# A fused decoder step on one core: the down bias as one product ahead of the expert loop, gate and up bias products issued together

## The chip, the cores and the metric

The kernel runs on one core of one Trainium2 chip. The metric is the device time of that core in microseconds (us); smaller is better. The core has five engines with queues of their own: PE (TensorE, matrix products; PEld is its loading of stationary operands), DVE (VectorE), ACT (ScalarE), POOL (GpSimd) and SP (SyncE, which here only issues transfers), and sixteen DMA engines that carry out the transfers of all queues. Engines meet only at semaphores.

## The reference

One inference step of a hybrid layer: a gated delta rule and a forgetting attention, merged, and then a mixture of experts. Only the last part is touched here. It works on 280 tokens (272 prompt rows, 8 sample rows), 32 experts, 4 chosen per token, all in float32:

```
logits = h @ w_router + b_router
top_val, top_idx = lax.top_k(logits, TOP_K)
top_w = jax.nn.softmax(top_val, axis=-1)
...
gate = jnp.minimum(xi @ w_gate[e] + b_gate[e], SWIGLU_LIMIT)
up = jnp.clip(xi @ w_up[e] + b_up[e], -SWIGLU_LIMIT, SWIGLU_LIMIT)
return ((up + 1.0) * gate * jax.nn.sigmoid(SWIGLU_ALPHA * gate)) @ w_down[e] + b_down[e]
...
return jax.ops.segment_sum(y[dest] * w_s[:, None], tok_s, num_segments=n_tok)
```

So each token gets the sum over its four experts of weight times (product plus b_down of that expert). The share of b_down in this is a product of the tokens' 32 weights (zero for experts not chosen) with the 32 x 1024 matrix b_down.

## The kernel before, in words

The kernel is a row of blocks. The first ones (up to some 600 us) compute the mixers; the block before the last computes the router, the four weights `w4` of each token, and for each expert a list of its tokens. The block at line 1568 is the expert loop, and the last block reads the experts' rows back from DRAM (`y_dram`), multiplies them by `w4` and adds them to the residual rows `xr`.

The loop runs one turn per expert, 32 turns here, with at most 64 token slots in a turn. Each engine has its own copy of the loop (`Fori`) and they meet at semaphores. A turn is:

- POOL gathers the turn's 64 rows of h into `xg` (an indirect DMA, line 1592), asked for during the turn before.
- PE waits for `xg`, puts the gate bias into bank 0 (`bias`, line 1629: a one-row product, ones times the bias row, for each 512-column half), transposes `xg` (line 1656), forms the next list (line 1625), then the gate product into bank 0, the up bias and the up product into bank 1, four transposes of the activated hidden state (line 1666), the down bias and the down product into bank 3. A product is eight k-steps of two 512-column halves; the halves go to output partitions 0 to 63 and 64 to 127. Each of its matmuls stands as two instructions in the trace, so a product is 32 instructions (line 1645).
- DVE and ACT clear the banks between the products; POOL scatters the turn's result `ysb` to `y_dram` (line 1608).

The weights `wg`, `wu` and `wd` have one buffer each (4 MB), loaded in halves of 2 MB. SP's loop (lines 1575 to 1583) sets the order of the transfers. For gate, then up, then down it waits until the first half was used (PE's fourth k-step, `gate0_used` and so on), issues the next expert's bias row of 4 KB into `brow`, issues the first half, waits until the product is finished (`gate_full`), and issues the second half. All of these go through one queue. The weights of turn 0 are loaded before the loop.

Of the kernel before, what the change touches and what calls it, by code (L numbers as in the profile page):

```python
# [14 lines left out]
ALU = mybir.AluOpType  # L15
ACT = mybir.ActivationFunctionType
AX = mybir.AxisListType

P = 128
D = 1024  # L20
# [75 lines left out]
def build(nc, i, o, ctx, stop):  # L96
    S = Sems(nc)

    def sb(name, shape, dt=F32, c=ctx):
        return c.enter_context(nc.sbuf_tensor(name, shape, dt))  # L100
# [35 lines left out]
    code = sb("code", [P, 3, NEXP])  # L136
    dest = sb("dest", [P, 3, NEXP, 2])
    hi64 = sb("hi64", [P, 1])
    cnt_i = sb("cnt_i", [P, 1], I32)
    ring = wg[:, :, :].rearrange("p k (s n) -> p s k n", s=2)  # L140
    qB = wu[:, 0:4, :].rearrange("p k (a n) -> p (k a) n", a=2)
# [1176 lines left out]
    lg = sb("lg", [P, 3, NEXP], c=blk3)  # L1318
    m8 = sb("m8", [P, 3, 8], c=blk3)
    ix8 = sb("ix8", [P, 3, 8], U32, c=blk3)  # L1320
    idf = sb("idf", [P, 3, TOPK], c=blk3)
    oh4 = sb("oh4", [P, 3, TOPK, NEXP], c=blk3)
    wsum = sb("wsum", [P, 3], c=blk3)
    rank = sb("rank", [P, 3, NEXP], c=blk3)
# [20 lines left out]
    with nc.Block() as block:  # L1345
# [97 lines left out]
        def _(dve):  # L1443
# [63 lines left out]
                me.step(nc.vector.max_index(ix8[:, t], m8[:, t], lg[:, t]))  # L1507
            tt(w4[:, :, :], m8[:, :, 0:TOPK], m8[:, :, 0:1].to_broadcast([P, 3, TOPK]), ALU.subtract).then_inc(S["w4_arg"], 1)
            me.settle()
            me.link(cp(idf[:, :, :], ix8[:, :, 0:TOPK]))  # L1510
            me.link(ts(idf[:, 2], idf[:, 2], valid[:, :], None, ALU.mult))
            for t in range(3):
                me.step(tt(oh4[:, t], spread(iota64[:, 0:NEXP], 1, TOPK), spread(idf[:, t], 2, NEXP), ALU.is_equal))
            me.settle()
            me.link(red(mask[:, :, :], oh4[:, :, :, :].rearrange("p t k e -> p t e k"), AX.X, ALU.add))
            ts(mask[:, 2], mask[:, 2], valid[:, :], None, ALU.mult).then_inc(S["mask"], 1)
# [41 lines left out]
    u1 = sb("u1", [P, 512], c=blk4)  # L1558
    hT2 = sb("hT2", [P, 4, P], c=blk4)
    ysb = sb("ysb", [P, 512], c=blk4)  # L1560
    brow = sb("brow", [1, 3, D], c=blk4)
    B = {"gate": brow[:, 0], "up": brow[:, 1], "down": brow[:, 2]}

    def turns(eng):

        return eng.value_load(cnt_i[0:1, 0:1], min_val=1, max_val=MAXPASS) * NEXP

    with nc.Block() as block:

        @block.sync  # L1570
        def _(sp):

            for name in ("gate", "up", "down"):
                sp.dma_start(B[name], i["b_" + name][0, 0:1, :]).then_inc(S[f"{name}_b_in"], 16)
            with sp.Fori(0, turns(sp) - 1) as turn:
                for name in ("gate", "up", "down"):

                    e = (turn + 1) % NEXP
                    sp.wait_ge(S[f"{name}0_used"], turn + 1)
                    sp.dma_start(B[name], i["b_" + name][0, bass.ds(e, 1), :]).then_inc(S[f"{name}_b_in"], 16)  # L1580
                    load_half(sp, name, e, 0)
                    sp.wait_ge(S[f"{name}_full"], turn + 1)
                    load_half(sp, name, e, 1)
# [31 lines left out]
        @block.tensor  # L1615
        def _(pe):
            mm, tr = nc.tensor.matmul, nc.tensor.transpose

            def lists(k, e):

                pe.wait_ge(S["oh"], k + 1)
                pe.wait_ge(S["idn"], k)
                for t in range(3):
                    n = TILE[t]
                    last = mm(bank[7][:, 0:2], oh[0:n, t].rearrange("p a s -> p (a s)"), dest[0:n, t, bass.ds(e, 1), :],
                              start=t == 0, stop=t == 2)
                last.then_inc(S["idx_full"], 1)

            def bias(turn, name, b):

                pe.wait_ge(S[f"{name}_b_in"], (turn + 1) * 16)
                for a in range(2):
                    mm(bank[b][64 * a:64 * a + 64, :], ones[0:1, 0:SLOTS], B[name][:, 512 * a:512 * a + 512], start=True, stop=False)  # L1637

            def product(turn, name, b, lhs):

                for k in range(KT):
                    if k % 4 == 0:
                        pe.wait_ge(S[f"{name}{k // 4}_in"], (turn + 1) * 16)
                    for a in range(2):
                        last = mm(bank[b][64 * a:64 * a + 64, :], lhs(k), W[name][:, k, 512 * a:512 * a + 512],  # L1645
                                  start=False, stop=k == KT - 1)
                    if k == 3:
                        last.then_inc(S[f"{name}0_used"], 1)
                last.then_inc(S[f"{name}_full"], 1)

            lists(0, 0)
            with pe.Fori(0, turns(pe)) as turn:
                pe.wait_ge(S["xg_in"], (turn + 1) * 16)
                bias(turn, "gate", 0)
                for k in range(KT):
                    last = tr(bank[6][:, SLOTS * k:SLOTS * k + SLOTS], xg[:, :].rearrange("s (p k) -> s k p", k=KT)[:, k],  # L1656
                              ident[0:SLOTS, 0:SLOTS])
                last.then_inc(S["xgT_full"], 1)
                lists(turn + 1, (turn + 1) % NEXP)
                pe.wait_ge(S["xT"], turn + 1)  # L1660
                product(turn, "gate", 0, lambda k: xT[:, k])
                bias(turn, "up", 1)
                product(turn, "up", 1, lambda k: xT[:, k])
                pe.wait_ge(S["h_act"], turn + 1)
                for t in range(4):
                    last = tr(bank[2][:, P * t:P * t + P], u1[:, :].rearrange("p (c t) -> p t c", t=4)[:, t], ident[:, :])  # L1666
                last.then_inc(S["hT_full"], 1)
                bias(turn, "down", 3)
                pe.wait_ge(S["hT2"], turn + 1)
                product(turn, "down", 3, lambda k: hT2[:, k % 4, 64 * (k // 4):64 * (k // 4) + 64])  # L1670

# [13 lines left out]
        def _(dve):  # L1685
# [117 lines left out]
```

## Time and profile before

| | us |
|---|---|
| three runs | 1674.18, 1674.60, 1676.86 |
| median | 1674.6 |
| span of the profiled execution, first to last instruction | 1682.7 |
| expert block, from its first bias transfer to the read-back | 617.1 to 1656.0 |
| read-back and sum, to the end | 1656.0 to 1682.7 |

For the profiled execution nothing beyond its span is given, and this stands 8.1 us above the median of the three runs. The profile page shows the engines' busy shares in forty slices; PE is busy 87% of the span, DVE 25%, ACT 10%, POOL 11%. TensorE's granted clock is given as a share of its full 2.4 GHz, so 0.50 is 1.2 GHz. The time of the expert block is read best turn by turn, from one copy of `xT` (line 1714, once a turn) to the next, and the state of the DMA engines from the share and the GB/s in the same windows. A share of 0.06 there is the work of one DMA engine of the sixteen.

### The profile page before, as it was taken

What the parts mean: (1) busy time and instruction counts of PE and PEld (TensorE: products, weight loads), DVE (VectorE), ACT (ScalarE), POOL (GpSimd) and SP (SyncE); (2) the same over time, 40 slices, a digit from 0 to 9 for tenths busy, and PEclk for the clock granted to TensorE, in tenths of its full rate; (3) what the DMA queues carried; (4) which work ended last, traced back from release to release, by engine and by line L of the source; (5) the groups of instructions that cost most, each with busy time, mean ns of one, the idle gap of its engine ahead of it and who ended that gap; (6) DMA issues with size and microseconds to landing.
All of it is one profiled execution on the core that took longest, in us unless ns stands there. A gap on an engine that the chain in (4) does not pass through costs nothing. (4 is left out here: it accounts for less than half of the span.)

```text
span 1682.7 us, 17214 instructions
## 1 busy us (share of the span) xinstructions
PE 1470.9 (87%) x6405; PEld 681.5 (41%) x6405; DVE 421.0 (25%) x875; ACT 166.7 (10%) x366; POOL 186.1 (11%) x163
## 2 busy tenths in 40 slices
PE   6999697999988969998998988998998899899891
PEld 5567486855625443333332322332332233233230
DVE  1157647532332231111111111111111111111113
ACT  1132313111000000000000000000000000000000
POOL 0043364300020000000000000000000000000000
PEclk9999797955578969999899999899899889989986
DMA  8435462100088328999999999999999999999964
GB/s 234 158 114 189 131 246 101 51 1 0 21 267 320 139 111 360 418 405 416 416 408 417 417 405 412 416 412 404 418 418 409 417 412 403 412 407 415 407 250 141
DMA packets 76615, 500.55 MB, mean 297 GB/s; under 512 B 11783, under 2 KB 16391, under 8 KB 51974
## 3 DMA queue, kind: packets, MB, share of 16 engines
q1 hardware_dynamic: 58678, 454.40, 67.7%
q0 software_dynamic: 7872, 25.70, 4.5%
q10 hardware_dynamic: 10032, 20.02, 3.4%
q8 instruction: 20, 0.33, 0.1%
q14 instruction: 13, 0.11, 0.0%
HBM read 485.82 MB, written 14.36 MB: 297 GB/s over the span
## 5 line engine op out<-in xcount | busy, mean ns | idle before, releaser
L1645 PE MATMUL bank<-wu,xT 128*64 128x512 f32 x1024 | 247.0, 633 | 40.2 <-DMA wu<-in_w_up 40.2
L1645 PE MATMUL bank<-wd,hT 128*64 128x512 f32 x1024 | 267.6, 683 | 0.0
L1645 PE MATMUL bank<-wg,xT 128*64 128x512 f32 x1024 | 239.0, 621 | 0.0
L481 PE MATMUL bank<-hT,wg 128*128 128x280 f32 x640 | 161.2, 412 | 0.1
L1645 PEld LDWEIGHTS bank<-wu,xT 128*64 128x64 f32 x1024 | 73.1, 145 | 212.4 <-issue 146.6
L1645 PEld LDWEIGHTS bank<-wd,hT 128*64 128x64 f32 x1024 | 79.8, 155 | 188.5 <-issue 156.7
L481 PEld LDWEIGHTS bank<-hT,wg 128*128 128x128 f32 x640 | 125.2, 197 | 34.6 <-issue 3.5
L1608 POOL DMA_INDIRECT y_dram<-ysb,idy x32 | 32.1, 1003 | 912.8 <-ACT ysb L1682 912.8
L1645 PEld LDWEIGHTS bank<-wg,xT 128*64 128x64 f32 x1024 | 73.3, 143 | 138.2 <-issue 134.3
L1637 PE MATMUL bank<-brow,ones 1*64 1x512 f32 x384 | 106.9, 633 | 4.7 <-DMA xg<-h_dram,idx 4.7
L1714 DVE COPY xT<-bank 128x512 f32<-128x512 f32 x32 | 22.1, 692 | 352.1 <-PE bank L1656 352.1
L315 POOL TENSOR_TENSOR wd<-wd,wu 128x2048 f32<-128x2048 f32 x16 | 73.5, 4619 | 153.9 <-ACT wu L348 88.0
L1723 DVE TENSOR_SCALAR u<-bank 128x512 f32<-128x512 f32 x32 | 22.1, 692 | 251.1 <-PE bank L1645 251.1
L1718 DVE TENSOR_SCALAR g<-bank 128x512 f32<-128x512 f32 x32 | 22.1, 692 | 229.5 <-PE bank L1645 229.5
L1666 PE MATMUL bank<-ident,u 128*128 128x128 f32 x128 | 24.0, 310 | 48.7 <-DVE u L1726 48.7
L1677 ACT ACTIVATE sig<-g 128x512 f32<-128x512 f32 x32 | 20.2, 632 | 338.9 <-DVE g L1718 338.9
L1679 ACT ACTIVATE hT<-bank 128x512 f32<-128x512 f32 x32 | 19.1, 597 | 346.5 <-PE bank L1666 346.5
L1666 PEld LDWEIGHTS bank<-ident,u 128*128 128x128 f32 x128 | 17.9, 209 | 76.9 <-DVE u L1726 76.9
L1592 POOL DMA_INDIRECT xg<-h_dram,idx x33 | 30.4, 922 | 152.8 <-DVE idx L1701 152.8
L1682 ACT ACTIVATE ysb<-bank 128x512 f32<-128x512 f32 x32 | 19.1, 597 | 284.3 <-PE bank L1645 284.3
L1070 PE MATMUL bank<-wd,wg 128*64 128x512 f32 x128 | 37.5, 728 | 7.8 <-DMA wd<-in_cache_v 7.8
L1637 PEld LDWEIGHTS bank<-brow,ones 1*64 1x64 f32 x384 | 18.6, 130 | 59.8 <-issue 51.1
(400 smaller groups left out, 1288.1 us busy)
## 6 DMA issues: line engine op xcount, KB each, us to landing
wu<-in_w_up SPq DMA_DIRECT2D x64, 2048.0 KB
wg<-in_w_gate SPq DMA_DIRECT2D x64, 2048.0 KB, 23.5
wd<-in_w_down SPq DMA_DIRECT2D x64, 2048.0 KB, 25.4
wg<-in_w_in ACTq DMA_DIRECT2D x9, 2048.0 KB, 9.9
wd<-in_cache_k SPq DMA_DIRECT2D x64, 256.0 KB, 3.5
wd<-in_cache_v SPq DMA_DIRECT2D x32, 256.0 KB, 4.5
wd<-in_cache_v POOLq DMA_DIRECT2D x32, 256.0 KB, 3.8
wg<-in_w_in SPq DMA_DIRECT2D x2, 2048.0 KB, 11.0
```

Of the source, the lines that this page charges most:

```text
L315: nc.gpsimd.tensor_tensor(kc[:, n % 4], kc[:, n % 4], q, ALU.mult).then_inc(S["kprod"], 1)
L481: last = mm(ps(b, P, T), w[:, k, P * c:P * c + P], hT[:, k], start=k == 0, stop=k == 7)
L1070: last = mm(bank[6][64 * a:64 * a + 64, :], stage[b % 2][:, 64 * n:64 * n + 64], kc[:, slot, n % 4], start=b == 0 and n < 2, stop=b == NS ...
L1592: nc.gpsimd.indirect_dma_start(out=xg[:, :], out_offset=None, in_=h_dram, in_offset=bass.IndirectOffsetOnAxis(ap=idx[0:SLOTS, 0:1], axis=0 ...
L1608: nc.gpsimd.indirect_dma_start(out=y_dram.rearrange("r h n -> (r h) n"), out_offset=bass.IndirectOffsetOnAxis(ap=idy[:, 0:1], axis=0), in_ ...
L1637: mm(bank[b][64 * a:64 * a + 64, :], ones[0:1, 0:SLOTS], B[name][:, 512 * a:512 * a + 512], start=True, stop=False)
L1645: last = mm(bank[b][64 * a:64 * a + 64, :], lhs(k), W[name][:, k, 512 * a:512 * a + 512], start=False, stop=k == KT - 1)
L1666: last = tr(bank[2][:, P * t:P * t + P], u1[:, :].rearrange("p (c t) -> p t c", t=4)[:, t], ident[:, :])
L1677: nc.scalar.activation(sig[:, :], g1[:, :], ACT.Sigmoid, scale=1.702).then_inc(S["sig"], 1)
L1714: cp(xT[:, :, :], ps(6, P, KT, SLOTS)).then_inc(S["xT"], 1)
L1718: ts(g1[:, :], ps(0, P, 512), 7.0, None, ALU.min).then_inc(S["gate_evac"], 1)
L1723: ts(u1[:, :], ps(1, P, 512), -7.0, 7.0, ALU.max, ALU.min).then_inc(S["up_evac"], 1)
```

## The change

The down bias leaves the loop. Ahead of it, DVE spreads the weights `w4` over the 32 experts (`wex`, built like the masks of the block before: compare, multiply, reduce), PE transposes them (`weT`, 32 x 296), six products of `weT` with `bdn` (the whole b_down, one transfer of 32 rows) fill banks 0 to 5, and DVE adds them to the residual `xr`. PE enters the loop after these adds. The down product starts its bank itself.

The gate and up bias products of a turn are issued together at the head of the turn, alternating between the two. The up row now lies in partition 32, so the two use different row groups of the array. PE waits for both bias rows and only then for `xg`. The index tile `idf` becomes `idf4` and lives longer. Scatter and read-back stay as they are.

```diff
-    brow = sb("brow", [1, 3, D], c=blk4)
-    B = {"gate": brow[:, 0], "up": brow[:, 1], "down": brow[:, 2]}
+    brow = sb("brow", [33, D], c=blk4)
+    B = {"gate": brow[0:1, :], "up": brow[32:33, :]}
+    bdn = sb("bdn", [NEXP, D], c=blk4)
...
-            for name in ("gate", "up", "down"):
+            sp.dma_start(bdn[:, :], i["b_down"][0]).then_inc(S["bdn_in"], 16)
+            for name in ("gate", "up"):
                 sp.dma_start(B[name], i["b_" + name][0, 0:1, :]).then_inc(S[f"{name}_b_in"], 16)
...
-                    sp.dma_start(B[name], i["b_" + name][0, bass.ds(e, 1), :]).then_inc(S[f"{name}_b_in"], 16)
+                    if name != "down":
+                        sp.dma_start(B[name], i["b_" + name][0, bass.ds(e, 1), :]).then_inc(S[f"{name}_b_in"], 16)
...
-            def bias(turn, name, b):
-                pe.wait_ge(S[f"{name}_b_in"], (turn + 1) * 16)
+            def biases(turn):
+                pe.wait_ge(S["gate_b_in"], (turn + 1) * 16)
+                pe.wait_ge(S["up_b_in"], (turn + 1) * 16)
                 for a in range(2):
-                    mm(bank[b][64 * a:64 * a + 64, :], ones[0:1, 0:SLOTS], B[name][:, 512 * a:512 * a + 512], start=True, stop=False)
+                    c = slice(512 * a, 512 * a + 512)
+                    mm(bank[0][64 * a:64 * a + 64, :], ones[0:1, 0:SLOTS], B["gate"][:, c], start=True, stop=False)
+                    mm(bank[1][64 * a:64 * a + 64, :], ones[32:33, 0:SLOTS], B["up"][:, c], start=True, stop=False)
...
             lists(0, 0)
+            pe.wait_ge(S["wex"], 1)
+            for t in range(3):
+                n = TILE[t]
+                last = tr(bank[6][0:NEXP, P * t:P * t + n], wex[0:n, t], ident[0:n, 0:n])
+            last.then_inc(S["weT_full"], 1)
+            pe.wait_ge(S["weT"], 1)
+            pe.wait_ge(S["bdn_in"], 16)
+            for t in range(3):
+                for a in range(2):
+                    last = mm(bank[EARLY[t][a]][0:TILE[t], :], weT[:, P * t:P * t + TILE[t]], bdn[:, 512 * a:512 * a + 512],
+                              start=True, stop=True)
+            last.then_inc(S["bd_full"], 1)
+            pe.wait_ge(S["bd_added"], 1)
             with pe.Fori(0, turns(pe)) as turn:
+                biases(turn)
                 pe.wait_ge(S["xg_in"], (turn + 1) * 16)
-                bias(turn, "gate", 0)
...
             rows()
+            for t in range(3):
+                tt(ohw[:, t], spread(iota64[:, 0:NEXP], 1, TOPK), spread(idf4[:, t], 2, NEXP), ALU.is_equal).then_inc(S["ohw"], 1)
+            for t in range(3):
+                tt(ohw[:, t], ohw[:, t], spread(w4[:, t], 2, NEXP), ALU.mult).then_inc(S["ohw"], 1)
+            nc.vector.tensor_reduce(wex[:, :, :], ohw[:, :, :, :].rearrange("p t k e -> p t e k"), AX.X, ALU.add).then_inc(S["wex"], 1)
+            dve.wait_ge(S["weT_full"], 1)
+            cp(weT[:, :], bank[6][0:NEXP, 0:2 * P + 40]).then_inc(S["weT"], 1)
             onehot(1, 1)
+            dve.wait_ge(S["bd_full"], 1)
+            for t in range(3):
+                for a in range(2):
+                    c = slice(512 * a, 512 * a + 512)
+                    last = tt(xr[0:TILE[t], t, c], xr[0:TILE[t], t, c], bank[EARLY[t][a]][0:TILE[t], :], ALU.add)
+            last.then_inc(S["bd_added"], 1)
```

Instruction order on PE at the loop's entry and in a turn, before (`brow` is the bias rows, `cnt_i` the count that gives the number of turns):

```order
L1625 MATMUL bank<-dest,oh 128x2 x3
L1566 TENSOR_LOAD cnt_i
L1566 ISA x2
L1652 UNCONDITIONAL_BRANCH
L1652 ISA
L1637 MATMUL bank<-brow,ones 64x512 x2
L1656 MATMUL bank<-ident,xg 128x64 x8
...
L1645 MATMUL bank<-wg,xT 64x512 x16
L1637 MATMUL bank<-brow,ones 64x512 x2
L1645 MATMUL bank<-wu,xT 64x512 x16
L1666 MATMUL bank<-ident,u 128x128 x4
L1637 MATMUL bank<-brow,ones 64x512 x2
```

And on PE at the same places now:

```order
L1632 MATMUL bank<-dest,oh 128x2 x3
L1661 MATMUL bank<-ident,wex 32x128 x2
L1661 MATMUL bank<-ident,wex 32x40
L1667 MATMUL bank<-bdn,weT 128x512 x4
L1667 MATMUL bank<-bdn,weT 40x512 x2
L1571 TENSOR_LOAD cnt_i
...
L1642 MATMUL bank<-brow,ones 64x512
L1643 MATMUL bank<-brow,ones 64x512
L1642 MATMUL bank<-brow,ones 64x512
L1643 MATMUL bank<-brow,ones 64x512
L1676 MATMUL bank<-ident,xg 128x64 x8
```

Nine matmuls stand between the first list and the load of the turn count, and that load comes after the wait for the adds. In a turn the up bias moved from behind the gate product to its head, and the down bias is gone.

On SP, one turn of the transfers before:

```order
L1580 DMA brow<-in_b_gate 1x1024
L1338 ISA
L1338 DMA wg<-in_w_gate 128x4096
L1338 ISA
L1338 DMA wg<-in_w_gate 128x4096
L1580 DMA brow<-in_b_up 1x1024
L1338 DMA wu<-in_w_up 128x4096 x2
L1580 DMA brow<-in_b_down 1x1024
L1338 DMA wd<-in_w_down 128x4096
```

And now:

```order
L1587 DMA brow<-in_b_gate 1x1024
L1338 ISA
L1338 DMA wg<-in_w_gate 128x4096
L1338 ISA
L1338 DMA wg<-in_w_gate 128x4096
L1587 DMA brow<-in_b_up 1x1024
L1338 DMA wu<-in_w_up 128x4096 x2
L1338 DMA wd<-in_w_down 128x4096
```

The down row is gone; the up row keeps its place in the queue, behind both halves of the gate weights and ahead of the up weights.

## Rows read from the trace of the kernel before

**Rows 1.** Page, share of the DMA engines in 40 slices of the span.
```profile
DMA  8435462100088328999999999999999999999964
```
**Rows 2.** Windows, one turn each: engines' busy us, PEclk, DMA share, GB/s.
```profile
746.71:774.93 28.22, 26.70 (x127) 9.54 (x127) 4.64 (x11) 1.83 (x3) 1.93 (x3) 1.00 1.02 415
935.05:965.49 30.44, 26.92 (x127) 9.45 (x128) 4.64 (x12) 1.83 (x3) 1.93 (x3) 1.00 1.01 414
1320.15:1357.03 36.88, 32.93 (x127) 10.79 (x127) 4.63 (x11) 1.82 (x3) 1.92 (x3) 0.81 1.01 414
```
**Rows 3.** Timeline, PE and PEld: start, us, instruction, idle before it, releaser.
```profile
815.82 9.99 PE L1645 MATMUL bank<-wu,xT 128*64 128x512 f32 x32 [2.29 <-DMA wu<-in_w_up]
...
905.26 0.14 PEld L1645 LDWEIGHTS bank<-wg,xT 128*64 128x64 f32 x2 [0.35 <-DMA wg<-in_w_gate]
...
912.16 3.65 PE L1645 MATMUL bank<-wu,xT 128*64 128x512 f32 x16 [1.93 <-DMA wu<-in_w_up]
917.39 3.65 PE L1645 MATMUL bank<-wu,xT 128*64 128x512 f32 x16 [1.58 <-DMA wu<-in_w_up]
...
1590.63 10.01 PE L1645 MATMUL bank<-wu,xT 128*64 128x512 f32 x32 [2.12 <-DMA wu<-in_w_up]
```
**Rows 4.** Windows of 4 us at the end of the weight transfers, columns as in rows 2.
```profile
1620.00:1624.00 4.00, 4.00 (x20) 1.19 (x18) 0.00 (x0) 0.00 (x0) 0.00 (x0) 0.95 0.95 398
...
1632.00:1636.00 4.00, 2.48 (x14) 0.94 (x10) 2.03 (x6) 0.00 (x0) 0.00 (x0) 1.00 0.06 25
1636.00:1640.00 4.00, 4.00 (x13) 1.12 (x14) 0.38 (x2) 0.60 (x1) 0.00 (x0) 0.69 0.01 4
```
**Rows 5.** Timeline, PE, one turn, and the next one's start.
```profile
932.92 1.07 PE L1637 MATMUL bank<-brow,ones 1*64 1x512 f32 x4
...
942.82 1.07 PE L1637 MATMUL bank<-brow,ones 1*64 1x512 f32 x4
943.82 3.65 PE L1645 MATMUL bank<-wu,xT 128*64 128x512 f32 x16
...
963.35 1.07 PE L1637 MATMUL bank<-brow,ones 1*64 1x512 f32 x4
```
**Rows 6.** Timeline, SP: issue of transfers in that turn.
```profile
939.69 0.25 SPq L1580 DMA_DIRECT2D brow<-in_b_gate  x1
...
947.52 0.25 SPq L1580 DMA_DIRECT2D brow<-in_b_up  x1
```
**Rows 7.** Timeline, all engines, from the loop's entry to the first weight transfer.
```profile
619.49 0.14 DVE L1705 COPY idn<-bank 128x1 f32<-128x1 f32 x1
...
624.10 1.97 PE L1637 MATMUL bank<-brow,ones 1*64 1x512 f32 x4 [4.72 <-DMA xg<-h_dram,idx]
...
635.12 0.27 SPq L1580 DMA_DIRECT2D brow<-in_b_gate  x1
```
**Rows 8.** Timeline of the block before: operations like the added ones.
```profile
553.46 27.73 PE L1424 MATMUL bank<-wd,mixT 128*128 128x512 f32 x64 [1.02 <-DVE mixT L1453]
...
567.50 1.28 DVE L1461 TENSOR_TENSOR xr<-xr,bank 128x512 f32<-128x512 f32 x2 [14.09 <-PE bank L1424]
...
609.60 0.69 DVE L1513 TENSOR_TENSOR oh<-iota,idf 128x128 f32<-128x128 f32 x3
610.33 0.82 DVE L1515 TENSOR_REDUCE mask<-oh 128x96 f32<-128x384 f32 x1
```
**Rows 9.** Windows, columns as in rows 2: TensorE's clock at two places.
```profile
560.00:580.00 20.00, 20.00 (x48) 8.93 (x47) 2.57 (x3) 1.65 (x4) 0.00 (x0) 1.00 0.31 129
...
624.10:634.00 9.90, 9.90 (x32) 4.38 (x34) 0.84 (x2) 0.00 (x0) 0.95 (x1) 0.50 0.09 26
```
**Rows 10.** Timeline, PE and ACT, last turn.
```profile
1614.21 1.07 PE L1637 MATMUL bank<-brow,ones 1*64 1x512 f32 x4
...
1626.75 7.09 PE L1645 MATMUL bank<-wu,xT 128*64 128x512 f32 x32
1637.04 8.78 PE L1645 MATMUL bank<-wd,hT 128*64 128x512 f32 x32
1645.96 0.60 ACT L1682 ACTIVATE ysb<-bank 128x512 f32<-128x512 f32 x1 [9.21 <-PE bank L1645]
```

More of the change, by code:

```diff
@@ L138, in build @@
     hi64 = sb("hi64", [P, 1])
+    idf4 = sb("idf4", [P, 3, TOPK])
     cnt_i = sb("cnt_i", [P, 1], I32)
@@ L1320, in build @@
     ix8 = sb("ix8", [P, 3, 8], U32, c=blk3)
-    idf = sb("idf", [P, 3, TOPK], c=blk3)
     oh4 = sb("oh4", [P, 3, TOPK, NEXP], c=blk3)
@@ L1509, in _ @@
             me.settle()
-            me.link(cp(idf[:, :, :], ix8[:, :, 0:TOPK]))
-            me.link(ts(idf[:, 2], idf[:, 2], valid[:, :], None, ALU.mult))
+            me.link(cp(idf4[:, :, :], ix8[:, :, 0:TOPK]))
+            me.link(ts(idf4[:, 2], idf4[:, 2], valid[:, :], None, ALU.mult))
             for t in range(3):
-                me.step(tt(oh4[:, t], spread(iota64[:, 0:NEXP], 1, TOPK), spread(idf[:, t], 2, NEXP), ALU.is_equal))
+                me.step(tt(oh4[:, t], spread(iota64[:, 0:NEXP], 1, TOPK), spread(idf4[:, t], 2, NEXP), ALU.is_equal))
             me.settle()
@@ L1560, in build @@
     ysb = sb("ysb", [P, 512], c=blk4)
-    brow = sb("brow", [1, 3, D], c=blk4)
-    B = {"gate": brow[:, 0], "up": brow[:, 1], "down": brow[:, 2]}
+    brow = sb("brow", [33, D], c=blk4)
+    B = {"gate": brow[0:1, :], "up": brow[32:33, :]}
+    bdn = sb("bdn", [NEXP, D], c=blk4)
+    wex = sb("wex", [P, 3, NEXP], c=blk4)
+    ohw = sb("ohw", [P, 3, TOPK, NEXP], c=blk4)
+    weT = sb("weT", [NEXP, 2 * P + 40], c=blk4)
+    EARLY = [(0, 1), (2, 3), (4, 5)]
     def turns(eng):
@@ L1645, in product @@
                         last = mm(bank[b][64 * a:64 * a + 64, :], lhs(k), W[name][:, k, 512 * a:512 * a + 512],
-                                  start=False, stop=k == KT - 1)
+                                  start=name == "down" and k == 0, stop=k == KT - 1)
                     if k == 3:
@@ L1651, in _ @@
             lists(0, 0)
+            pe.wait_ge(S["wex"], 1)
[11 more added lines that the diff above has]
+            pe.wait_ge(S["bd_added"], 1)
             with pe.Fori(0, turns(pe)) as turn:
+                biases(turn)
                 pe.wait_ge(S["xg_in"], (turn + 1) * 16)
-                bias(turn, "gate", 0)
+                pe.sem_inc(S["xg_seen"], 1)
                 for k in range(KT):
@@ L1661, in _ @@
                 product(turn, "gate", 0, lambda k: xT[:, k])
-                bias(turn, "up", 1)
                 product(turn, "up", 1, lambda k: xT[:, k])
@@ L1667, in _ @@
                 last.then_inc(S["hT_full"], 1)
-                bias(turn, "down", 3)
                 pe.wait_ge(S["hT2"], turn + 1)
@@ L1709, in _ @@
             rows()
-            onehot(1, 1)
+            for t in range(3):
+                tt(ohw[:, t], spread(iota64[:, 0:NEXP], 1, TOPK), spread(idf4[:, t], 2, NEXP), ALU.is_equal).then_inc(S["ohw"], 1)
+            dve.wait_ge(S["ohw"], 3)
+            for t in range(3):
+                tt(ohw[:, t], ohw[:, t], spread(w4[:, t], 2, NEXP), ALU.mult).then_inc(S["ohw"], 1)
+            dve.wait_ge(S["ohw"], 6)
+            nc.vector.tensor_reduce(wex[:, :, :], ohw[:, :, :, :].rearrange("p t k e -> p t e k"), AX.X, ALU.add).then_inc(S["wex"], 1)
+            dve.wait_ge(S["weT_full"], 1)
+            cp(weT[:, :], bank[6][0:NEXP, 0:2 * P + 40]).then_inc(S["weT"], 1)
+            onehot(1, 1)
+            dve.wait_ge(S["bd_full"], 1)
[4 more added lines that the diff above has]
+            last.then_inc(S["bd_added"], 1)
             with dve.Fori(0, turns(dve)) as turn:
```

## The prediction, written before the changed kernel ran

> **What bounds the kernel now.** I read the page's slices first, then windows one turn long, then the waits on the weights, then the end of the weight stream, and last the turn's own chain. The slices show the DMA engines at nine tenths or more from about 670 us to 1600 us [rows 1], and the turn windows give a share of 1.01 to 1.02 and 414 GB/s whether a turn takes 28.2, 30.4 or 36.9 us [rows 2]. So the expert loop runs at the pace of its weights. PE is nearly always busy too, but that is an average over turns in which it catches up (28.2 us, no wait, clock 1.00) and turns in which it waits and then runs part of the time at 1.2 GHz (36.9 us, clock 0.81). What holds PE in such turns is the up weights: their first halves are waited for at 815.82 and again 24 turns later at 1590.63 [rows 3]. That is (1590.63 - 815.82) / 24 = 32.28 us per turn, the true period of the stream. A half follows the half before it after 917.39 - 912.16 = 5.2 us; between the gate's second half (the tiny stall at 905.26) and the up's first half it is 6.9 us [rows 3], and the turn's gather and scatter fall there.
>
> The end of the stream says more. At 1620 to 1624 us all engines work (share 0.95), but from about 1624 to 1636.6 the share is 0.06 and 25 GB/s [rows 4], which is one engine of sixteen working alone, 12.6 us late. The only transfers that are not spread evenly are the bias rows: one row of 4 KB each, 3 a turn, 93 in all behind turn 0. I read the tail as these rows, all on one engine: 12.6 / 93 = 0.135 us each, 0.4 us a turn. A half has landed only when its slowest engine is done, so this one engine sets the 32.28 us.
>
> By its own chain PE needs less. From a turn's head to the up bias it is 942.82 - 932.92 = 9.9 us [rows 5]; from the start of an up product that does not wait to the down product 1637.04 - 1626.75 = 10.3 us [rows 10]; the down product takes 7.1 us as the up product does.
>
> **The change part by part.**
> *Down bias out of the turn.* Its 1.0 us lies mostly under ACT's copy of the transposed state; PE starts the down product perhaps 0.2 us earlier. The up bias between gate and up product is 943.82 - 942.82 = 1.0 us [rows 5] and goes from there. At the head stand four products instead of two, in two row groups. No row of before shows two row groups side by side, so I bound them: 1.0 us as the two do now, or 1.9 us if they go one after another. I take 1.0. The Trainium skill says the same in "TensorE: Matmul & The Clock Gate", Part 3 (products in different row groups run at the same time, some nanoseconds apart); by its rule this is 1.0 us, and no run here shows it yet. PE's chain becomes 9.9 + 10.1 + 7.1 = 27.1 us against a stream of 32.1, so all of this lies under the transfers and is worth nothing in 31 of 32 turns.
>
> *Down rows out of the queue.* 31 rows x 0.135 us = 4.2 us less on the late engine, and the stream ends that much earlier. The bound below is 0 (the tail is something else); above, 8.4 us, if the up row in partition 32 also leaves for another engine. I take 4.2. The Trainium skill, "DMA: Bandwidth & Descriptors", section "Why a DMA increments its semaphore by 16 and not by 1", has a transfer on few engines use the lowest-numbered ones whatever partition it goes to; by that both rows stay on one engine and the sum is 4.2, otherwise 8.4. The one late engine in the trace agrees for rows of partition 0.
>
> *A new wait at the head of the turn.* The up row is issued behind the gate's two halves [rows 6] in the same queue, so it cannot be there before the gate's second half has passed the late engine. Now that moment is 905.26, while the turn's head is about 899.3; PE passes it with only the gate row in hand. With the change PE stands at the head until then, and behind it stand the transposes of `xg`, the next list (so POOL's next gather) and the gate product. Per turn the wait is 32.1 - 27.1 = 5.0 us, in one piece, in place of the two waits of 1 to 2.3 us for the up weights. It moves PE later against the stream, but the queue holds four halves (20.8 us) at that moment, and PE frees the gate's first half 6.8 us later (939.69 - 932.92, rows 5 and 6), so the DMA engines do not run dry.
>
> *The block ahead of the loop* stands on the path: the first weight transfer waits for PE's first gate product [rows 7]. DVE is free at 619.63. Compare and multiply 0.73 us each, reduce 0.82 [rows 8]: 621.9. Three transposes and hand-over about 0.6, copy of `weT` about 0.5 (below the 0.64 us of a full-width piece): 623.0. The gather that PE waits for now ends at 624.1, so 4.5 us of DVE's time are hidden up to here. Then six products of full width, 12 instructions: 27.73 / 64 = 0.433 us each at clock 1.00 [rows 8, 9], 5.2 us; at 0.50, 10.4 us. Before, the clock stayed at 0.50 for the first 9.9 us of PE's work here [rows 9]; I take 8.0 us: 631.0. Six adds of 0.64 us [rows 8] are 3.9 us: 634.9, and nothing hides them. PE loads the turn count only then, about 0.8 us by the half microsecond that this load takes elsewhere: 635.7. Against 624.10 [rows 7] that is +11.6 (bounds +8.8 and +14.0). Turn 0 then takes 635.12 - 624.10 = 11.0 us to its first weight transfer [rows 7], at the low clock; the same stretch warm is 6.8 us. With PE warmed by the products but idle during the adds I take 1.4 us of these 4.2 as gained. The start costs +10.2 us, between +4.6 and +14.0.
>
> *The end.* Now PE starts the last turn at 1614.21, waits for no weights, loses some 3.4 us to the low clock (two products of 8.7 and 8.8 us, not 7.1), and ends at 1645.8 [rows 10]. Afterwards it starts when the last up row is there. Before, that moment is 1590.63 + 32.28 - 6.9 = 1616.0 (four halves ahead of the stream's end, 1636.6 - 20.8, says 1615.8). So 1616.0 - 4.2 + 10.2 = 1622.0, plus 27.1, plus 3.0 for the low clock after a wait of 5 us: 1652.1. The read-back behind it is unchanged.
>
> *Sum.* 1652.1 - 1645.8 = +6.3 us on a span of 1682.7. The medians lie 8.1 us below that span; 6.3 us on the median is 1680.9.
>
> **The rivals.**
> (a) *The clock pays it back.* If the six products lift TensorE's clock at once and it stays up, the start costs +4.6 and the last turn loses nothing: 1616.0 - 4.2 + 4.6 + 27.1 = 1643.5, 2.3 us before the old end: 1672.3, no slower than before. It decides from the point where the six products take under about 5.5 us and turn 0 gets to its transfer in 7. For it: PE streams without a break for longer than in turn 0 today. Against it: 9.9 busy us at 0.50 in this very place [rows 9], and an idle stretch of about 4 us during the adds.
> (b) *The bias rows spread.* The up row goes over another engine, the stream saves 8.4 us: +2.1, and with a cheap start (+4.6) it is -3.5: 1671. For it: partition 32 is a new target. Against it: nothing in the profile ties the engine to the partition.
> (c) *PE becomes the bound.* A wait of 5 us before every turn brings the low clock into every turn. The turn at 0.81 has 32.9 us of PE work against 26.9 [rows 2], so 27.1 + 6.0 = 33.1 us, 1.0 above the stream: up to +31 us over 31 turns, 1712. Against it: a turn without a wait follows such a turn, and runs warm, as the turns of 28.2 us do now.
> (d) *The head wait is not there*, since the up row slips past the weights. Then only start and stream count: 10.2 - 4.2 = +6.0, 1680.6, the same number by another way.
>
> **How the numbers follow.** The forecast has 0.60, (a) 0.17, (b) 0.10, (c) 0.05, (d) 0.08. The low bound is near (a)'s 1672.3. At the high end the start costs 14.0, the four bias products 1.9 us, and the last turn loses 6.0 us to the clock: 1616.0 - 4.2 + 14.0 + 27.1 + 0.9 + 6.0 = 1659.8, +14.0, 1688.6. Range 1673 to 1689. What a measurement of this kernel tells from no change is about 0.2%, 3.3 us. Slower is the forecast, (c) and (d), 0.73; within it (a), 0.17; faster (b), 0.10. The likeliest case alone runs from 1678 to 1686.
>
> **What would show it.** In the changed profile: PE's first bias product of the loop near 635.7 and the first weight transfer of the loop near 645; no down row in the transfers; a wait of about 5 us at each head from about the eighth turn on, on the up row or the gate weights, and none for the up weights; a stream period near 32.1 us; the lone engine working some 8.4 us at the end, not 12.6; four bias products in 1.0 us. I am wrong if the loop starts before 632, if the period stays 32.28 or falls under 32.0, or if the turns grow beyond 32.5 with the DMA share under 1.

## The result, and the profile after

The changed kernel takes 1690.67 us (median of 5 runs, 1686.22 to 1694.32), the kernel before beside it 1674.6 us (5 runs, 1673.49 to 1680.29). The ratio is 1.0082, with a 95% interval from 1.0062 to 1.0103: slower by 13.7 us (10.4 to 17.2). The forecast was 1680.9 us. The direction was right; the time lies 1.7 us above the range (by the interval of the ratio it is between 1685.0 and 1691.8), and the change is 2.2 times the 6.3 us forecast. The profiled execution of after is the one of 1690.67 us, with a span of 1689.1 us.

The page's slices, the granted clock and the share of the DMA engines, read as in [rows 1]:

```profile
PEclk9999797955678958998998898989988998898986
DMA  7435462100178326999999999999999999999964
```

The slice before the full ones has become a 6 where it was an 8: the weights start later. Then the queue is as full as before.

The start, in order of time, answers to [rows 7] (start in us, duration in us, engine, line, operation, idle time before it and what ended it):

```profile
617.24 0.14 DVE L1723 COPY idn<-bank 128x1 f32<-128x1 f32 x1
...
619.60 0.78 PE L1661 MATMUL bank<-ident,wex 128*32 128x128 f32 x3 [2.48 <-DVE wex L1734]
620.42 0.46 DVE L1736 COPY weT<-bank 32x296 f32<-32x296 f32 x1 [0.88 <-PE bank L1661]
...
620.93 10.75 PE L1667 MATMUL bank<-bdn,weT 32*128 32x512 f32 x12 [0.55 <-DVE weT L1736]
...
631.72 3.67 DVE L1742 TENSOR_TENSOR xr<-xr,bank 128x512 f32<-128x512 f32 x6 [10.11 <-PE bank L1667]
...
636.63 1.08 PE L1642 MATMUL bank<-brow,ones 1*64 1x512 f32 x1 [4.95 <-issue]
636.64 1.11 PE L1643 MATMUL bank<-brow,ones 1*64 1x512 f32 x1
...
646.95 0.27 SPq L1587 DMA_DIRECT2D brow<-in_b_gate  x1
...
647.42 0.38 SPq L1338 DMA_DIRECT2D wg<-in_w_gate  x1
```

The six products are one block of 10.75 us, the adds follow in 3.67 us, and PE is back 1.24 us after them. From the copy `idn`, which both kernels have at the same place, to the first weight transfer it is 30.2 us; before it was 16.1. The windows over the two stretches (columns as in [rows 2]) show the clock of the products:

```profile
620.00:632.00 12.00, 11.13 (x14) 3.17 (x13) 1.44 (x5) 0.00 (x0) 0.00 (x0) 0.50 0.05 19
632.00:636.60 4.60, 0.00 (x0) 0.00 (x0) 3.39 (x6) 0.00 (x0) 0.00 (x0) 0.50 0.00 2
```

It is 0.50, which is 1.2 GHz, from the first product to the last and through the adds.

In the loop the wait at the head of the turn is there. First its total over the trace (us, times, longest), and then PE at the head of three turns, the last one to its end:

```profile
PE bank L1642 <- DMA brow<-in_b_up: 69.8, 23, 5.3
```

```profile
724.07 0.61 PE L1642 MATMUL bank<-brow,ones 1*64 1x512 f32 x1 [1.79 <-DMA brow<-in_b_up]
...
981.47 0.61 PE L1642 MATMUL bank<-brow,ones 1*64 1x512 f32 x1 [1.06 <-DMA brow<-in_b_up]
981.47 0.64 PE L1643 MATMUL bank<-brow,ones 1*64 1x512 f32 x1
...
982.48 1.15 PE L1676 MATMUL bank<-ident,xg 64*128 64x64 f32 x8
...
1622.07 1.08 PE L1642 MATMUL bank<-brow,ones 1*64 1x512 f32 x1 [5.27 <-DMA brow<-in_b_up]
...
1626.52 9.57 PE L1651 MATMUL bank<-wg,xT 128*64 128x512 f32 x32
1635.92 7.03 PE L1651 MATMUL bank<-wu,xT 128*64 128x512 f32 x32
...
1645.91 7.09 PE L1651 MATMUL bank<-wd,hT 128*64 128x512 f32 x32 [0.69 <-ACT hT L1697]
```

The first wait ends at 724.07, the last at 1622.07, 28 turns apart: a period of 32.07 us, where before had 32.28 [rows 3]. The 23 waits lie between 0.6 and 5.3 us, 3.0 us on average, and six of these 29 turns have none. There is no wait for the up weights any more. The clock pays for the head wait: the gate product behind it is slow. In the page's groups (busy us, mean ns of one instruction) it costs 711 ns against 592 of the up product; before, the two cost 621 and 633 ns:

```profile
L1651 PE MATMUL bank<-wg,xT 128*64 128x512 f32 x1024 | 280.8, 711 | 0.0
...
L1651 PE MATMUL bank<-wu,xT 128*64 128x512 f32 x1024 | 225.1, 592 | 0.0
```

Single turns, as in [rows 2], of 30 to 32 us at any clock, with the DMA share always 1.01:

```profile
1016.54:1048.57 32.03, 29.82 (x123) 10.82 (x124) 4.64 (x12) 1.82 (x3) 1.47 (x2) 0.83 1.01 413
1144.17:1174.88 30.71, 24.73 (x123) 9.28 (x123) 4.63 (x12) 1.82 (x3) 2.37 (x3) 0.99 1.01 417
```

The end of the weight stream, as in [rows 4]:

```profile
1628.00:1632.00 4.00, 4.00 (x12) 1.09 (x10) 0.00 (x0) 0.00 (x0) 0.58 (x1) 0.56 0.96 410
1632.00:1636.00 4.00, 4.00 (x22) 1.34 (x20) 0.00 (x0) 0.00 (x0) 0.00 (x0) 1.00 0.33 90
1636.00:1640.00 4.00, 4.00 (x22) 1.32 (x20) 1.39 (x2) 0.63 (x1) 0.00 (x0) 1.00 0.07 29
1640.00:1644.00 4.00, 2.95 (x14) 0.70 (x10) 0.96 (x2) 0.00 (x0) 0.00 (x0) 1.00 0.04 16
```

One engine works alone (share 0.06 to 0.07) from about 1633 to 1642.5, 9.5 us, and not 12.6.

**One ruler for all runs.** The code up to the copy `idn` is the same work in every kernel here, and yet the copy falls between 614.2 and 620.2 us. A difference of two spans contains that. So I cut every profiled execution in four: from the copy to the loop's first weight transfer (A), from there to the end of the weight stream, when its last engine is done (B; read in windows of 1 us, so good to about half a microsecond), from there to PE's last down product (C), and the rest (D). Each row is one execution. In us:

| kernel | A | B | C | D | A to D |
|---|---|---|---|---|---|
| before, the execution shown | 16.1 | 1001.0 | 9.2 | 36.9 | 1063.2 |
| before, another execution (x0) | 16.3 | 1000.4 | 6.5 | 36.3 | 1059.5 |
| after | 30.2 | 995.1 | 10.5 | 36.1 | 1071.9 |
| after, another execution (x4) | 30.5 | 994.6 | 8.7 | 36.3 | 1070.1 |
| x1 down part alone | 30.1 | 995.5 | 7.8 | 36.1 | 1069.5 |
| x2 pair alone | 13.1 | 998.6 | 7.1 | 36.8 | 1055.6 |
| x3 up row early | 30.5 | 996.9 | 5.0 | 36.4 | 1068.8 |
| x5 before, rows in 16 pieces | 16.0 | 1002.3 | 7.1 | 37.0 | 1062.4 |
| x6 products behind the loop | 16.4 | 995.3 | 10.9 | 36.2 | 1058.8 |
| x7 x6, early, 16 pieces | 17.0 | 998.0 | 4.8 | 36.1 | 1055.9 |
| x8 no rows in the loop | 15.4 | 985.4 | 5.1 | 36.2 | 1042.1 |
| x9 rows twice | 16.0 | 1015.8 | 4.3 | 36.0 | 1072.1 |
| x10 bias matrices, products behind | 15.3 | 985.9 | 4.4 | 36.7 | 1042.3 |

(In x10 two small copies stand ahead of the copy `idn`, 0.4 us.) Against x0 the two executions of after are longer by 13.9 and 14.2 in A, shorter by 5.3 and 5.8 in B, longer by 4.0 and 2.2 in C: +12.4 and +10.6 us, within the interval of 10.4 to 17.2 us.

### The profile page after: what moved, and what is told of

Read it like the earlier page. It is cut to its first block and busy times, and to the rows that moved or that the text cites. A ratio compares the mean times of both kernels' runs of the same rounds, so it can differ in the third digit from the quotient of the medians.

```text
span 1689.1 us, 16973 instructions
## 1 busy us (share of the span) xinstructions
PE 1420.0 (84%) x6292; PEld 683.4 (40%) x6292; DVE 430.1 (25%) x889; ACT 166.6 (10%) x366; POOL 185.8 (11%) x163
## 5 line engine op out<-in xcount | busy, mean ns | idle before, releaser
L1651 PE MATMUL bank<-wg,xT 128*64 128x512 f32 x1024 | 280.8, 711 | 0.0
L1651 PE MATMUL bank<-wd,hT 128*64 128x512 f32 x1024 | 237.6, 618 | 22.0 <-ACT hT L1697 22.0
L1651 PE MATMUL bank<-wu,xT 128*64 128x512 f32 x1024 | 225.1, 592 | 0.0
L1651 PEld LDWEIGHTS bank<-wg,xT 128*64 128x64 f32 x1024 | 82.8, 164 | 170.4 <-issue 169.8
L1651 PEld LDWEIGHTS bank<-wd,hT 128*64 128x64 f32 x1024 | 73.1, 142 | 164.4 <-issue 136.3
L1615 POOL DMA_INDIRECT y_dram<-ysb,idy x32 | 32.1, 1003 | 815.7 <-ACT ysb L1700 815.7
L1642 PE MATMUL bank<-brow,ones 1*64 1x512 f32 x128 | 43.1, 745 | 74.8 <-DMA brow<-in_b_up 69.8
L1599 POOL DMA_INDIRECT xg<-h_dram,idx x33 | 30.5, 923 | 259.0 <-DVE idx L1719 259.0
L1642 PEld LDWEIGHTS bank<-brow,ones 1*64 1x64 f32 x128 | 7.6, 140 | 102.6 <-issue 102.6
L1632 PE MATMUL bank<-dest,oh 128*128 (+3 forms) x198 | 43.1, 322 | 2.3 <-DVE oh L1711 2.3
L1676 PEld LDWEIGHTS bank<-ident,xg 64*128 64x128 f32 x256 | 30.6, 201 | 34.0 <-issue 34.0
## 6 DMA issues: line engine op xcount, KB each, us to landing
wg<-in_w_in SPq DMA_DIRECT2D x2, 2048.0 KB, 10.5
```

What stands on the lines that cost most here:

```text
L1599: nc.gpsimd.indirect_dma_start(out=xg[:, :], out_offset=None, in_=h_dram, in_offset=bass.IndirectOffsetOnAxis(ap=idx[0:SLOTS, 0:1], axis=0 ...
L1615: nc.gpsimd.indirect_dma_start(out=y_dram.rearrange("r h n -> (r h) n"), out_offset=bass.IndirectOffsetOnAxis(ap=idy[:, 0:1], axis=0), in_ ...
L1642: mm(bank[0][64 * a:64 * a + 64, :], ones[0:1, 0:SLOTS], B["gate"][:, c], start=True, stop=False)
```

## The experiments

Ratios are against the kernel before on the same chip, each with its 95% interval. The repeats set the ruler: **x0_before_again** is the kernel before once more, **x4_after_again** the changed one, without an edit.

> The kernel before, once more. The changed kernel's profiled execution lasted 1689.1 us from first to last instruction and 1690.67 us in all, so span and time differ by 1.6 us; the profiled execution of before, with a span of 1682.7 us, then was some 9 us longer than its median of 1674.6. Theory (the last turns of before fell badly for the TensorE clock in that execution): a second profile has a span near 1673 to 1679 us, the stream of weights still has its period of 32.28 us per turn, and PE ends the last turn 3 to 6 us after the last engine of the stream instead of 9.2 us. Rival (something before the expert loop was slower in that execution): the loop looks the same, and the first weight transfer of the loop starts at 627 to 630 us instead of 635.1. Time 1674 to 1677 in both cases.

> The changed kernel once more, beside the others of this call. If losses add up, down ahead alone (+0.59%) and the pair alone (-0.12%) make +0.47%, some +8 us; the first measurement said +0.82% [0.62, 1.03]. Theory: those two add up but for the wait at the head, which costs 2 to 5 us more once the stream has fewer rows; +8 to +13 us. In the profile: first weight transfer 30.2 us behind the copy of idn, stream from first transfer to its last engine 995 to 997 us, PE's end 7 to 11 us behind that.

x0 gave 1.0002 (0.9985 to 1.0018), 1677.08 us; x4 gave 1.0103 (1.0065 to 1.0141), 1691.06 us. x0 also shows that the execution of before from which the prediction was read was a long one: C is 6.5 us, not 9.2, and the copy comes 3.2 us earlier. So of the 6.9 us between the two spans each of the two explanations given above has a part.

**x1_down_ahead_only: the down part without the pair.** The up bias goes back between gate and up product:

```
-                biases(turn)
...
+                bias(turn, "gate", 0)        # behind the wait for xg, as before
...
                 product(turn, "gate", 0, lambda k: xT[:, k])
+                bias(turn, "up", 1)
                 product(turn, "up", 1, lambda k: xT[:, k])
```

> Only the down bias moves ahead of the loop; gate and up bias products stay where they were in the turn. Theory (start block on the path costs 14 us, 31 rows fewer on the late engine give back 4 to 6, the head wait costs the rest): +8 us on before, so half to two thirds of the +14 us of the whole change; first weight transfer of the loop about 14 us further behind the copy of idn than before; no wait at a turn's head, waits for the up weights again. Rival (the wait at the head of each turn makes the loss): 0 to +2 us.

Measured 1.0059 (1.0041 to 1.0077), 1685.94 us. A and B are those of after (30.1, 995.5); C is 7.8, and the up weights are waited for instead of the row (54.8 us in 29 waits). The start block and the shorter stream belong to the down part, and it carries most of the loss.

**x2_pair_only: the pair without the down part.** The kernel before with `biases(turn)` at the head of the turn and the up row in partition 32; the down row and its bias stay in the turn.

```
             with pe.Fori(0, turns(pe)) as turn:
+                biases(turn)
                 pe.wait_ge(S["xg_in"], (turn + 1) * 16)
-                bias(turn, "gate", 0)
```

> Only the gate and up bias products are issued together at the head; the down bias stays in the turn with its row, and nothing stands ahead of the loop. Theory: the stream of weights keeps its start and its period of 32.28 us, PE waits 2 to 5 us for the up row at the head of most turns, and what is lost is lost once, at the end, since PE starts its last turn only when the up row is there: +4 to +6 us. Rival (the waits at the head slow every turn): the period grows beyond 32.5 us and the time by 10 us or more. Rival (start block is all): 0, within 2 us.

Measured 0.9988 (0.9968 to 1.0009), 1672.93 us: no difference, and not the +4 to +6 us expected. The head wait is there (56.1 us in 24 waits), yet the pair gains at the start, which the prediction's sum did not have. PE in the first turn:

```profile
614.11 1.11 PE L1646 MATMUL bank<-brow,ones 1*64 1x512 f32 x1
614.12 1.11 PE L1647 MATMUL bank<-brow,ones 1*64 1x512 f32 x1
...
619.16 1.12 PE L1667 MATMUL bank<-ident,xg 64*128 64x64 f32 x8 [3.06 <-DMA xg<-h_dram,idx]
```

The bias products now stand ahead of the wait for the gather and run under it; A is 13.1 us instead of 16.3. In after the start block has swallowed this gain, since there the gather is long done at 636.63. The two parts alone add to +0.47%, the whole is +0.82% and +1.03%. The 3.2 us (0.19%) that only the pair alone can gain explain part of the gap. B of x2 is 1.8 us shorter than that of x0 with as many rows; no theory here has that.

**x3_up_row_early: after, with the up row issued beside the gate row**, so that it stands ahead of the gate's two halves.

```
-                    if name != "down":
-                        sp.dma_start(B[name], ...)
+                    if name == "gate":
+                        for row in ("gate", "up"):
+                            sp.dma_start(B[row], ...)
```

> The changed kernel, but the up row is issued right behind the gate row, ahead of the gate's two halves, so it is there a stream's two halves (10 us) sooner. Theory: the wait at the head goes, waits move to the weights, the start block stays: 4 to 6 us less than the changed kernel, +8 to +10 us on before, and PE ends nearer to the end of the stream. Rival (the wait is only where PE happens to idle and costs nothing): as the changed kernel, +14 us.

Measured 1.0048 (1.0029 to 1.0067), 1684.41 us. The head wait is gone and the up weights are waited for again, longer in all:

```profile
PE bank L1652 <- DMA wu<-in_w_up: 88.5, 41, 3.9
```

C falls from 10.5 and 8.7 to 5.0 us, B is 1.8 to 2.3 us longer. So the 70 us of waits in the loop were never a loss of 70 us, and taking them away isn't a gain of 70: what counts is how far behind the stream PE stands at its end. How much the head wait costs there is known only roughly. From A to D, x3 is 3.1 and 1.3 us shorter than the two executions of after; by the ratios it is 0.34% and 0.55% below them, 5.7 and 9.2 us. And the edit is not only the removal of the wait, since it also moves a transfer in the queue.

**x6_down_behind_loop: after, with the six products and adds behind the loop**, in banks that are free there. Preparation of `weT` stays ahead.

```
-            pe.wait_ge(S["bdn_in"], 16)
-            (six products into EARLY, ahead of the loop; the wait for the adds)
             with pe.Fori(0, turns(pe)) as turn:
                 ...
+            pe.wait_ge(S["bdn_in"], 16)
+            (the same six products; DVE adds them behind its own loop)
```

> The changed kernel with the six down bias products and the six adds behind the expert loop instead of ahead; the small matrix weT is still made ahead of it. Theory (the start block costs 14 us since nothing covers it, while PE idles before the first gather lands and both engines idle while the last scatter drains): the first weight transfer comes 13 to 14 us behind the copy of idn, products and adds take 5 to 9 us before the read-back can start, which waits 10 us for the scatter anyhow; 12 to 15 us less than the changed kernel, so 0 to 5 us faster than before. Rival (the start is not the cost): as the changed kernel.

Measured 0.9994 (0.9971 to 1.0017), 1675.74 us. The loss of after is gone. Behind the last turn, PE, DVE and SP:

```profile
1637.30 5.53 PE L1685 MATMUL bank<-bdn,weT 32*128 32x512 f32 x12
...
1642.87 3.66 DVE L1764 TENSOR_TENSOR xr<-xr,bank 128x512 f32<-128x512 f32 x6 [12.97 <-PE bank L1685]
1647.52 1.75 SPq L1792 DMA_DIRECT2D wg<-y_dram  x4
```

PE comes from the down product, so the same twelve instructions take 5.53 us and not 10.75. Products and adds end at 1646.5, under the last scatter, and the read-back starts 10.1 us behind PE's down product, as in before. A is 16.4 us, B keeps the shorter stream. What the stream gains is lost again at its end (C 10.9), as in after, so the gain of up to 5 us that was expected is not there.

**x5_before_rows_spread: the kernel before with each bias row moved as 16 pieces of 64 numbers.** If the bytes of the rows sat on one engine, this would spread them.

```
-    brow = sb("brow", [1, 3, D], c=blk4)
+    brow = sb("brow", [1, 3, 16, 65], c=blk4)      # 64 used, 1 skipped
...
-  sp.dma_start(B[name], i["b_" + name][0, bass.ds(e, 1), :])
+  sp.dma_start(B[name], i["b_" + name][0, bass.ds(e, 1), :].rearrange("o (a b) -> o a b", a=16))
```

> The kernel before with one edit: each bias row is stored as 16 pieces of 64 with one element between them, so that its transfer has 16 pieces of 256 bytes. Theory (93 rows of 4 KB on one engine make it run 12.6 us longer than the others and set the period): all engines end together, no stretch with a share of 0.06 at the end; the stream lasts 988 to 990 us from the first transfer, not 1001; period of the waits near 31.9 us; 8 to 12 us faster than before. Rival (the late engine is slow for another reason): share 0.06 for some 12 us remains, time within 2 us of before.

Measured 1.0024 (1.0003 to 1.0045), 1678.47 us; not the 8 to 12 us faster that was expected. The pieces are there: the page counts 79495 packets where before has 76615. That is 2880 more, or 30 for each of the 96 rows (93 in the loop, 3 ahead of it). Under 512 B it is 14759 against 11783, 31 more per row:

```profile
DMA packets 79495, 500.56 MB, mean 297 GB/s; under 512 B 14759, under 2 KB 19367, under 8 KB 54854
```

But the lone engine is there too, at the end of the stream:

```profile
1624.00:1628.00 4.00, 3.18 (x16) 1.06 (x16) 0.00 (x0) 0.00 (x0) 0.00 (x0) 1.00 0.59 218
1628.00:1632.00 4.00, 2.55 (x14) 0.77 (x12) 0.00 (x0) 0.00 (x0) 0.00 (x0) 1.00 0.08 33
1632.00:1636.00 4.00, 2.48 (x14) 1.04 (x12) 2.25 (x7) 0.11 (x1) 0.00 (x0) 1.00 0.06 25
```

While one engine works alone, a count of packets is a count of that engine's. First x0 from 1621 to 1631, then x5 from 1629 to 1637; the row of the last down product passes in both:

```profile
DMA packets 20, 0.27 MB, mean 27 GB/s; under 512 B 3, under 2 KB 3, under 8 KB 4
```

```profile
DMA packets 18, 0.21 MB, mean 27 GB/s; under 512 B 5, under 2 KB 5, under 8 KB 5
```

In x0 one packet lies between 2 and 8 KB: the whole row, on the late engine. In x5 there is none, and 5 small packets in place of the 32 of a row: most of the pieces went over other engines. So the row did spread, and the engine was late all the same. The bytes of the rows on one engine can't be the whole explanation; what holds the late engine in x5 is open.

**x8_no_rows_in_loop and x9_rows_twice: none and double.** x8 is the kernel before without bias rows in SP's loop; PE waits for the first rows only, and expert 0's rows serve every turn, so the other experts' biases are left out. x9 loads every row a second time, into a buffer that nobody reads.

```
x8  -  sp.dma_start(B[name], i["b_" + name][0, bass.ds(e, 1), :]).then_inc(S[f"{name}_b_in"], 16)
x9  +  sp.wait_ge(S[f"{name}_two"], turn * 16 + 16)
x9  +  sp.dma_start(btwo[:, q], i["b_" + name][0, bass.ds(e, 1), :]).then_inc(S[f"{name}_two"], 16)
```

> The kernel before without any bias row in the loop: every turn uses the rows of expert 0, loaded once (left out: the other experts' biases). Spreading the rows over 16 pieces left the lone engine at the end and the stream at 1002 us, so the rows' bytes on one engine don't make it. Theory A (each row costs the late engine some 0.17 us as a transfer, in one piece or in 16): the stream lasts 984 to 988 us from first transfer to last engine, all engines end within 2 us of each other; 10 to 14 us faster than before. Theory B (one engine is slower by itself and the rows hardly matter): a lone engine remains for 6 us or more, stream 993 to 998 us; 3 to 8 us faster at most.

> The kernel before with each bias row of the loop loaded twice, the second time into a buffer that nothing reads: 186 row transfers instead of 93. Theory A (0.17 us for each row on the late engine): stream 1015 to 1019 us, a lone engine for some 28 us at the end, 13 to 18 us slower than before. Theory B (rows hardly matter): stream 1001 to 1004 us, lone engine for 12 to 15 us, within 3 us of before.

x8: 0.9913 (0.9885 to 0.9942), 1662.54 us, 14.6 us less. x9: 1.0086 (1.0054 to 1.0119), 1690.0 us, 14.4 us more. The end of the stream in x8, and then in x9:

```profile
1612.00:1616.00 4.00, 3.72 (x18) 1.53 (x20) 1.25 (x6) 0.60 (x1) 0.00 (x0) 1.00 0.60 254
1616.00:1620.00 4.00, 4.00 (x20) 1.29 (x18) 0.00 (x0) 0.00 (x0) 0.00 (x0) 1.00 0.00 0
```

```profile
1628.00:1632.00 4.00, 3.64 (x18) 0.85 (x16) 1.38 (x2) 0.63 (x1) 0.00 (x0) 1.00 0.64 226
1632.00:1636.00 4.00, 2.36 (x12) 0.58 (x8) 0.00 (x0) 0.00 (x0) 0.00 (x0) 1.00 0.06 27
1636.00:1640.00 4.00, 3.65 (x16) 1.06 (x16) 0.00 (x0) 0.00 (x0) 0.00 (x0) 1.00 0.07 29
1640.00:1644.00 4.00, 2.50 (x12) 1.09 (x14) 2.41 (x7) 0.60 (x1) 0.00 (x0) 1.00 0.07 29
1644.00:1648.00 4.00, 4.00 (x22) 1.33 (x20) 0.00 (x0) 0.00 (x0) 0.00 (x0) 1.00 0.02 8
```

Without rows the engines end within about 2 us of each other; with twice the rows the lone stretch grows to about 15 us, though 28 were expected. The stream B over the number of rows is a line: 985.4 for none, 995.1 for 62, 1000.4 for 93, 1015.8 for 186. That is (995.1 - 985.4) / 62 = 0.16, (1000.4 - 985.4) / 93 = 0.16 and (1015.8 - 985.4) / 186 = 0.16 us for each row of 4 KB. The packet records of x9's trace give the same from the engine's side: in the lone stretch, just before 1636, two rows pass it one behind the other, 0.161 us from the start of one to the start of the next. So whole rows do lie on the late engine, and their time on it is what the stream pays.

**x7_behind_early_spread: x6 with the up row early and the rows in 16 pieces.** The edits are those of x6, x3 and x5 together.

> As x6, and the up row issued with the gate row, and the two rows stored in 16 pieces. Theory: no lone engine at the end, stream 988 to 990 us, no wait at the head, start as in x6; 12 to 17 us faster than before. Rival (PE's own chain, with the low clock in it, becomes the bound once the stream is shorter): 5 to 8 us faster than before, with turns of 28 us and the DMA share under 1.

Measured 0.9983 (0.9964 to 1.0003), 1672.4 us: unclear, at most a small gain, and not the 12 to 17 us expected. C is 4.8 as in x3, but B is 998.0, 2.7 us more than in x6. The pieces don't help here either, and a lone engine is still there at the end (share 0.04 to 0.08 up to 1630).

**x10_matrices_behind: no rows at all.** x8 says that the rows cost some 14 us, so this kernel loads the whole b_gate and b_up once (32 rows each, in partitions 0 to 31 and 32 to 63), keeps the down product behind the loop, and picks the expert's row in the product itself: DVE copies one column of the identity, 64 times side by side, into `one`, and `one` times the matrix is that row for all 64 slots. All of the reference is computed. (Semaphores are left out below.)

```
-    brow = sb("brow", [33, D], c=blk4)
+    bgu = sb("bgu", [2 * NEXP, D], c=blk4)
+    one = sb("one", [2 * NEXP, SLOTS], c=blk4)
...
+            def select(e):
+                for p0 in (0, NEXP):
+                    c_ = ident[p0:p0 + NEXP, p0:p0 + NEXP][:, bass.ds(e, 1)]
+                    cp(one[p0:p0 + NEXP, :], c_.to_broadcast([NEXP, SLOTS]))
...
-   mm(bank[0][...], ones[0:1, 0:SLOTS], B["gate"][:, c], start=True, stop=False)
-   mm(bank[1][...], ones[32:33, 0:SLOTS], B["up"][:, c], start=True, stop=False)
+   mm(bank[0][...], one[0:NEXP, :], B["gate"][:, c], start=True, stop=False)
+   mm(bank[1][...], one[NEXP:2 * NEXP, :], B["up"][:, c], start=True, stop=False)
```

> The down correction behind the loop as in x6, and gate and up biases from the whole 32-row matrices, loaded once: DVE makes a one-hot block for the turn's expert, the bias products are 32 rows deep in two row groups, and no row is transferred in the loop. All of the reference is computed. Theory A: stream 984 to 988 us, no wait for a row at the head, start as in x6; 12 to 18 us faster than before. Theory B: stream 993 to 998 us, 5 to 8 us faster.

Measured 0.9882 (0.9854 to 0.9911), 1657.38 us (1653.9 to 1661.14), against 1676.3 for before on the same chip: 1.2% faster than the kernel before (0.9 to 1.5%), and further below the changed one. PE at the first turn, then the end of the stream:

```profile
620.53 1.10 PE L1642 MATMUL bank<-bgu,one 32*64 32x512 f32 x1 [1.80 <-issue]
620.54 1.11 PE L1643 MATMUL bank<-bgu,one 32*64 32x512 f32 x1
```

```profile
1612.00:1616.00 4.00, 2.72 (x14) 1.33 (x16) 1.56 (x6) 0.60 (x1) 0.00 (x0) 1.00 0.80 340
1616.00:1620.00 4.00, 4.00 (x20) 1.29 (x18) 0.00 (x0) 0.00 (x0) 0.00 (x0) 1.00 0.01 4
```

A bias product over 32 rows takes as long as one over a single row (1.10 us against 1.08, both at a granted clock of 0.50). B is 985.9 us, that of x8 within the reading, and no engine is late.

## Why the prediction was right in its direction and short in its size

**What bounds the kernel** held: a share of 1.01 in every turn window, a period of 32.07 us where 32.1 was said, and no turn stretched by PE.

**The start block** is the step that failed: "Before, the clock stayed at 0.50 for the first 9.9 us of PE's work here; I take 8.0 us". The row that I cited gave 10.4 us, and I took less without a row for it. The products took 10.75 us at 0.50. The hand-over to PE was 1.24 us (0.8 said), the adds 3.67 (3.9 said), the preparation of `weT` 3.5 us as said. Turn 0 took 646.95 - 636.63 = 10.3 us to its transfer, against 11.0 before: 0.7 gained of the 1.4 counted. The start costs 13.9 to 14.2 us in place of 10.2; my upper bound was the value. x1 has it without the pair, and x6, which only moves products and adds behind the loop, has none of it.

**The down rows out of the queue** were worth 5.3 to 5.8 us, not 4.2; right in sign and in mechanism, low in size. "All on one engine" holds for whole rows (x0 and x9), but each takes 0.161 us of that engine, and 31 of them 5.0 us. The tail of 12.6 us over 93 rows gives only how late the last engine is against the others, and these are held up too: in x8 most of them end about 984 us behind the first transfer, where in before they end at 1624.3 - 635.6 = 988.7. That the buffers come free sooner is my reading of it. What the mechanism does not cover is x5: rows in 16 pieces spread, and the stream is as long (1002.3).

**The wait at the head** came as forecast in place and kind, with none for the up weights, and the loop went on at the stream's pace. In size it was smaller: 3.0 us on average in 23 waits where 5.0 was said for every turn, and only the longest, 5.27 us in the last turn, reached that. It is the last one that entered the sum. It came from 724.07 on, in the fourth turn and not about the eighth. **The end** holds too: the last turn was to start at 1622.0 and did at 1622.07, and took 30.9 us where 27.1 + 3.0 was said. But 1622.07 comes from misses that cancel. The start was 3.8 us dearer, the stream 1.7 us shorter (1001.0 - 995.1 = 5.9, not 4.2), and this execution reached the block 2.2 us earlier.

**The base** was the second fault. The spans differ by 6.4 us, as forecast by 6.3, and the times by 13.7. The sum was set against an execution whose last turn ended 9.2 us behind the stream; x0 has 6.5. So 2.7 us of the cost of the end were hidden in the base, and that is most of what the start doesn't explain: 6.3 + 3.8 for the start, 1.3 less for the stream, and +2.8 for C (measured +3.1 on average; said 1652.1 - (1636.6 - 4.2 + 10.2) = 9.5, so +0.3) make 11.6 us. The 2 us from there to 13.7 lie within the interval of the ratio; nothing here settles them. All of this compares single executions, two of after and one repeat of before.

**The rivals.** (a) fell: the clock did not rise during the products. (b) fell: a lone engine is still there for 9.5 us, and the stream gained 5.6 and not 8.4 us. (c) fell: the low clock does come into many turns (0.83 in the window shown), but the stream covers it. (d) fell: the head wait is there. The pair of row groups does run side by side: at 981.47 both start in the same hundredth, and four products are over after 982.48 - 981.47 = 1.0 us. At the low clock they take 1.9 us (1622.07 to 1623.98).

## What to carry to other kernels

Work that was taken out of a loop hidden under its transfers and put ahead of it was paid in full here, 14 us, with its products at a granted clock of 0.50; the same work behind the loop, under a scatter that drains, cost nothing that could be measured (x6). In a queue that is full, ask what each transfer puts on the engine that ends last, and not only how many bytes it has: 93 rows of 4 KB, under 0.1% of the traffic, cost 15 us until the rows came as whole matrices once (x10). And before a sum is set against one profiled execution, see how that one stands to the median, and where in it the excess lies.

## What was not expected of the hardware

A row of 4 KB between the weight halves costs the stream 0.16 us, as long as it takes on the one engine that carries it. In 16 pieces it costs no less (1002.3 us with 93 rows in x5), though the pieces spread; why is open. One engine falls behind, and it goes when the rows go (x8, x10). An instruction of 512 columns takes 1.1 us by its record at 1.2 GHz over 32 rows as over one. And waits of up to 5 us at the heads of 23 turns cost little in all, 1 to 3 us by the stretches and 6 to 9 by the ratios of x3, while the mean granted clock of the whole execution is 0.87 with them (after) and 0.88 without (x3), against 0.89 in x0.
